# A transformer step on one core: rotating the homes of weight blocks, a later rotation end, an earlier mask

## The edit

Three things move. The three places in which A11, A21 and A12 are loaded and summed rotate from pair to pair (`place`, `home`), the last sum is written over A11 and not over A12 and is made right after the third product's lower half (before: after the fifth's), and the loads wait for other products accordingly. The end of the second rotation goes from ahead of the seventh product's lower half to the end of the pair, behind the next pair's `sums_next`. At the opening of the attention stage the mask's load goes ahead of the two loads of the kept block, and the first scores (`qk`, `qk_past`) go between the halves of the first opening product. Beside these, one wait of the first fast pair on TensorE moves from its second product to its third.

```diff
     blocks, o = at("blocks", [128, 4, KH * 128], F32, o)
-    blk = [blocks[:, place, :] for place in (2, 0, 3, 1)]
+    blk = [blocks[:, place, :] for place in (0, 2, 3, 1)]
...
-    BLOCK = (0, 0, None, 2, 1, 3, 1)
+    ROLE = (0, 0, None, 2, 1, 3, 0)
+
+    def place(v, role):
+
+        return 3 if role == 3 else (0, 2, 1)[((0, 2, 1).index(role) + v) % 3]
+
+    def home(v, n):
+
+        return place(v, ROLE[n])
...
         for v in range(1, FAST):
             sp.wait_ge(sp_lo, product(v - 1, 3) + 1)
-            load_block(PLAIN + v, 2)
+            load_block(PLAIN + v, 0, place(v, 0))
+            sp.wait_ge(sp_lo, product(v - 1, 4) + 1)
             sp.wait_ge(s_made, 4 * v)
-            load_block(PLAIN + v, 0)
+            load_block(PLAIN + v, 2, place(v, 2))
             sp.wait_ge(sp_lo, product(v - 1, 5) + 1)
-            load_block(PLAIN + v, 3)
+            load_block(PLAIN + v, 3, 3)
             sp.wait_ge(sp_lo, product(v - 1, 6) + 1)
-            load_block(PLAIN + v, 1)
+            load_block(PLAIN + v, 1, place(v, 1))
...
                 pool.wait_ge(st_mm, product(FAST - 1, 5) + 1)
+                pool.dma_start(mask[:, :], a["mask"]).then_inc(tabs_loaded, 16)
                 for n, dst in enumerate((hhi, hlo)):
                     pool.dma_start(dst[:, 0:KH, HALF:N], b12_d[n]).then_inc(b12_loaded, 16)
-                pool.dma_start(mask[:, :], a["mask"]).then_inc(tabs_loaded, 16)
...
             if v == 0:
                 pe.wait_ge(t_lo, 3 * KH)
-                pe.wait_ge(rope_b, 2 * PLAIN)
             if v >= 2:
                 pe.wait_ge(combined, 5 * (v - 2) + 5)
             step(1, b_, "T2", True)
+            if v == 0:
+                pe.wait_ge(rope_b, 2 * PLAIN)
             step(2, c_, "T1", True)
...
                 if i == 0 and k == 0:
-                    opening(0, 0, KT)
+                    opening(0, 0, KH)
                     pe.wait_ge(combined, 5 * FAST)
                     qk(i, 0)
                     qk_past(i, 0)
+                    opening(0, KH, KT)
...
         def sums_last(v):
 
-            vec.wait_ge(sp_lo, product(v, 4) + 1)
+            a11, a12 = place(v, 0), place(v, 1)
+            vec.wait_ge(sp_lo, product(v, 1) + 1)
             vec.wait_ge(s_made, 4 * v + 3)
-            nc.vector.tensor_tensor(blk[1], blk[1], blk[0], ALU.subtract).then_inc(s_made, 1)
+            vec.wait_ge(blk_loaded[a12], 16 * (PLAIN + v + 1))
+            nc.vector.tensor_tensor(blk[a11], blk[a12], blk[a11], ALU.subtract).then_inc(s_made, 1)
...
             fast_lo(v, 2)
+            sums_last(v)
...
             fast_lo(v, 4)
-            sums_last(v)
...
             fast_lo(v, 5)
-            if turns:
-                turn_end(NKV + 2 * before + 1)
             vec.wait_ge(s_made, 4 * v + 4)
             fast_lo(v, 6)
...
             if v + 1 < FAST:
                 fast_lo(v + 1, 0)
                 sums_next(v + 1)
+            if turns:
+                turn_end(NKV + 2 * before + 1)
```

More of the change, by code:

```diff
@@ L411, in sync_program, with load_block @@
             load(a["w_in"][d], *raw_use(G_Q, 1, U, 0, d))
-        def load_block(u, b):
+        def load_block(u, b, at_):
             d, h = NKV + 2 * u + b // 2, b % 2
-            sp.dma_start(blk[b], a["w_in"][d][:, KH * 128 * h:KH * 128 * h + KH * 128]).then_inc(blk_loaded[b], 16)
+            sp.dma_start(blk[at_], a["w_in"][d][:, KH * 128 * h:KH * 128 * h + KH * 128]).then_inc(blk_loaded[at_], 16)
         sp.wait_ge(h_lo, KT)
@@ L421, in sync_program @@
                     sp.wait_ge(sp_lo, 4 * (u - 1) + n + 1)
-                load_block(u, b)
+                load_block(u, b, b)
         for v in range(1, FAST):
             sp.wait_ge(sp_lo, product(v - 1, 3) + 1)
-            load_block(PLAIN + v, 2)
+            load_block(PLAIN + v, 0, place(v, 0))
+            sp.wait_ge(sp_lo, product(v - 1, 4) + 1)
             sp.wait_ge(s_made, 4 * v)
-            load_block(PLAIN + v, 0)
+            load_block(PLAIN + v, 2, place(v, 2))
             sp.wait_ge(sp_lo, product(v - 1, 5) + 1)
-            load_block(PLAIN + v, 3)
+            load_block(PLAIN + v, 3, 3)
             sp.wait_ge(sp_lo, product(v - 1, 6) + 1)
-            load_block(PLAIN + v, 1)
+            load_block(PLAIN + v, 1, place(v, 1))
         sp.wait_ge(st_mm, product(FAST - 1, 2) + 1)
@@ L1207, in sum_hi @@
         def sum_hi(v, n):
-            g, src = product(v, n), stmp[:, :] if n == 2 else blk[BLOCK[n]]
+            g, src = product(v, n), stmp[:, :] if n == 2 else blk[home(v, n)]
             act.wait_ge(s_made, 4 * v + {1: 3, 2: 1, 3: 2, 6: 4}[n])
@@ L1293, in scalar_program @@
                 fourth_hi(5)
-            block_hi(product(v, 4), 1, PLAIN + v)
+            block_hi(product(v, 4), place(v, 1), PLAIN + v)
             if v == 0:
@@ L1300, in scalar_program @@
             if v + 1 < FAST:
-                block_hi(product(v + 1, 0), 0, PLAIN + v + 1)
+                block_hi(product(v + 1, 0), place(v + 1, 0), PLAIN + v + 1)
         act.wait_ge(st_mm, product(FAST - 1, 1) + 1)
@@ L1638, in fast_lo @@
         def fast_lo(v, n):
-            lower(product(v, n), stmp[:, :] if n == 2 else blk[BLOCK[n]])
+            lower(product(v, n), stmp[:, :] if n == 2 else blk[home(v, n)])
         def form_sum(form, k, terms):
@@ L1709, in sums_first @@
         def sums_first(v):
-            u = PLAIN + v
-            vec.wait_ge(blk_loaded[2], 16 * (u + 1))
+            u, a21 = PLAIN + v, place(v, 2)
+            vec.wait_ge(blk_loaded[a21], 16 * (u + 1))
             vec.wait_ge(blk_loaded[3], 16 * (u + 1))
@@ L1715, in sums_first @@
                 vec.wait_ge(dense_mm, NKV + CREDIT)
-            nc.vector.tensor_tensor(stmp[:, :], blk[2], blk[3], ALU.add).then_inc(s_made, 1)
+            nc.vector.tensor_tensor(stmp[:, :], blk[a21], blk[3], ALU.add).then_inc(s_made, 1)
         def sums_next(v):
+            a11, a21 = place(v, 0), place(v, 2)
             vec.wait_ge(s_made, 4 * v + 1)
-            nc.vector.tensor_tensor(blk[2], blk[0], blk[2], ALU.subtract).then_inc(s_made, 1)
+            nc.vector.tensor_tensor(blk[a21], blk[a11], blk[a21], ALU.subtract).then_inc(s_made, 1)
             vec.wait_ge(s_made, 4 * v + 2)
-            nc.vector.tensor_tensor(blk[0], stmp[:, :], blk[0], ALU.subtract).then_inc(s_made, 1)
+            nc.vector.tensor_tensor(blk[a11], stmp[:, :], blk[a11], ALU.subtract).then_inc(s_made, 1)
         def sums_last(v):
-            vec.wait_ge(sp_lo, product(v, 4) + 1)
+            a11, a12 = place(v, 0), place(v, 1)
+            vec.wait_ge(sp_lo, product(v, 1) + 1)
             vec.wait_ge(s_made, 4 * v + 3)
-            nc.vector.tensor_tensor(blk[1], blk[1], blk[0], ALU.subtract).then_inc(s_made, 1)
+            vec.wait_ge(blk_loaded[a12], 16 * (PLAIN + v + 1))
+            nc.vector.tensor_tensor(blk[a11], blk[a12], blk[a11], ALU.subtract).then_inc(s_made, 1)
         def combine(v, n, out, in0, in1, step):
```

## The program it belongs to

```python
D_MODEL, SEQ, DEC_SEQ, PAST_LEN = 2048, 128, 512, 256
N_HEADS, N_KV_HEADS, HEAD_DIM, WINDOW = 16, 4, 128, 128
h = rmsnorm(x, n1g) * (1 + sc1) + sh1
u = h @ w_in                                   # (tokens, 2048) @ (2048, 9216)
glu_in, q, k, v, ga, gb = jnp.split(u, SPLITS, axis=-1)
conv_out = conformer_conv(glu_in, ...)         # a * sigmoid(gt), conv of width 31, norm, swish
att = latent_attention(rope_2d(q), rope_2d(k), v, ctx_k, ctx_v, sink)
#   valid = |qpos - kpos| <= 128; s_loc = where(valid, q k^T * scale, -1e30)
mixed = (sigmoid(ga) * conv_out + sigmoid(gb) * (att @ w_attn_out)) @ w_out
x = x + g1 * mixed                             # then 16 experts with capacity routing
```

## Baseline

| what | value |
| --- | --- |
| time, median of 3 runs (lowest, highest) | 3150.67 us (3148.2, 3152.05) |
| profiled execution: its own time, span | 3149.7 us, 3148.1 us |
| TensorE busy, VectorE busy, ScalarE busy | 2979.4, 2160.8, 1419.4 us |
| granted TensorE clock, mean | 0.98 |
| VectorE idle for the swap's DMA (`rbs<-rb`) from 225 to 470 us | 42.4 us in 13 waits, the longest 6.5 |
| lower half of a block on VectorE (L1633), a sum of blocks (L1716, L1721, L1723, L1729) | 1.22 us each |
| from issue to landing, 625 to 660 us: mask (192 KB); kept block, upper and lower (1,280 KB each) | 18.2 us; 10.4 and 18.6 us |

### Its profile

How to read it: one execution, slowest core, us unless ns; L and a number is a source line. 1 busy time by engine, 2 the same in 40 slices (tenths; PEclk the granted TensorE clock), 3 DMA queues, 4 the chain that set the end, 5 groups by cost and what they waited for, 6 DMA issues and landing times.

```text
span 3148.1 us, 50666 instructions
## 1 busy us (share of the span) xinstructions
PE 2979.4 (95%) x20058; PEld 2513.4 (80%) x20058; DVE 2160.8 (69%) x2392; ACT 1419.4 (45%) x1629; POOL 288.1 (9%) x448
## 2 busy tenths in 40 slices
PE   5999999989999999989999998699999999999995
PEld 4899989979999999989999998466666666666664
DVE  5767766656666666575144333899998999999995
ACT  3322223323333333333121222477777777777775
POOL 0011110011111111010011111000000000000000
PEclk9999999999999999999999999899999999999997
DMA  9544333364545454453345334899999999999994
GB/s 399 224 136 120 113 116 105 113 238 172 188 179 201 157 202 165 162 208 118 123 159 188 131 117 152 322 378 377 383 367 387 386 388 386 383 379 374 377 393 150
DMA packets 135493, 756.74 MB, mean 240 GB/s; under 512 B 17616, under 2 KB 32000, under 8 KB 60880
## 3 DMA queue, kind: packets, MB, share of 16 engines
q1 hardware_dynamic: 102992, 636.54, 52.9%
q0 software_dynamic: 32336, 117.83, 12.2%
HBM read 686.84 MB, written 60.91 MB: 238 GB/s over the span
## 4 chain that ended last, share of the span: by engine, by line
PE 72%; DVE 11%; DMA 7%; issue 5%; ACT 3%; POOL 1%; SPq 0%; DVEq 0%; ACTq 0%; POOLq 0%
PE pu L1095 24%; PE pu L732 10%; PE pu L733 10%; PE pu L734 10%; DVE elo L2203 4%; PE pt L711 2%; PE pt L913 2%; DMA raw<-in_w_ada 2%; ACT ehi L1472 2%; PE pu L814 2%; PE pu L816 2%; PE pu L817 2%; DMA rbs<-rb 1%; PE ps L883 1%; PE ps L891 1%
## 5 line engine op out<-in xcount | busy, mean ns | idle before, releaser
L2203 DVE TENSOR_TENSOR elo<-ering,ehi 128x2048 fp32r<-128x2048 f32 x384 | 874.6, 2288 | 108.4 <-ACT ehi L1472 104.0
L1472 ACT CAST ehi<-ering 128x2048 fp32r<-128x2048 f32 x384 | 731.5, 1912 | 239.6 <-PE pu L1095 239.4
L732 PE MATMUL pu<-hhi,whi 128*128 128x320 f32 x2144 | 680.8, 318 | 14.4 <-DVE hlo L1973 9.3
L734 PE MATMUL pu<-hhi,wlo 128*128 128x320 f32 x2144 | 664.6, 310 | 0.0
L733 PE MATMUL pu<-hlo,whi 128*128 128x320 f32 x2144 | 664.5, 310 | 0.0
L732 PEld LDWEIGHTS pu<-hhi,whi 128*128 128x128 f32 x2144 | 404.5, 189 | 23.5 <-issue 15.9
L733 PEld LDWEIGHTS pu<-hlo,whi 128*128 128x128 f32 x2144 | 404.6, 189 | 1.6
L734 PEld LDWEIGHTS pu<-hhi,wlo 128*128 128x128 f32 x2144 | 404.1, 188 | 0.0
L1095 PE MATMUL pu<-ehi,xhi 128*80 128x512 f32 x1024 | 322.1, 396 | 2.2 <-DVE elo L2203 0.2
L1095 PE MATMUL pu<-ehi,xlo 128*80 128x512 f32 x1024 | 320.6, 394 | 0.0
L1095 PE MATMUL pu<-elo,xhi 128*80 128x512 f32 x1024 | 320.2, 394 | 0.0
(11 more groups left out here) (368 smaller groups left out, 4511.1 us busy)
## 6 DMA issues: line engine op xcount, KB each, us to landing
ering<-in_w_experts SPq DMA_DIRECT2D x384, 1024.0 KB, 8.1
raw<-in_w_ada SPq DMA_DIRECT2D x96, 1024.0 KB, 8.1
blocks<-in_w_in SPq DMA_DIRECT2D x72, 512.0 KB, 4.4
raw<-in_w_in SPq DMA_DIRECT2D x34, 1024.0 KB, 4.9
raw<-in_w_attn_out SPq DMA_DIRECT2D x16, 1024.0 KB, 5.7
raw<-in_w_out SPq DMA_DIRECT2D x16, 1024.0 KB, 4.8
gates_tanh<-th POOLq DMA_DIRECT2D x32, 320.0 KB, 2.4
gl<-gates_tanh POOLq DMA_DIRECT2D x32, 320.0 KB, 3.5
```

Source lines behind the costliest of these rows:

```text
L732: nc.tensor.matmul(o, whi[:, dk, w:w + 128], hi[:, kt, cols], start=kt == 0, stop=False)
L734: last = nc.tensor.matmul(o, wlo[:, dk, w:w + 128], hi[:, kt, cols], start=False, stop=kt == kts - 1)
L1472: nc.scalar.copy(ehi[:, j % AHEAD, :], ering[:, slot, :]).then_inc(ex_hi, 1)
L2203: nc.vector.tensor_tensor(elo[:, j % AHEAD, :], ering[:, slot, :], ehi[:, j % AHEAD, :].bitcast(F32), ALU.subtract).then_inc(ex_lo, 1)
```

## Expected

TensorE, waiting for VectorE, was taken to bound the two stretches that change; 24 + 1.5 us from the pairs and 8 us from the opening make 33.5 us, giving 3117 us, range 3107 to 3131.

## On the chip

The edit hardly moved the run time (-0.29%).

The changed kernel takes 3142.39 us (median of 20 runs, 3139.28 to 3149.12); the kernel before took 3151.93 us in as many runs. The ratio is 0.9971, with a 95% interval of 0.9964 to 0.9978. So the change gains about 9.5 us, a little over a quarter of the 33.5 us that were forecast, and 3142 us lies above the range.

The account below looks back on a forecast made before the run.

Parts of the forecast that it names:

- 25.5 us from the pairs: In the pairs: 24 of 30.6 us lost over ten periods, plus 1.5 of 3.4 us ahead of the first pair's second product.
- 8 us from the opening: At the attention opening: TensorE stands 10.5 us for the mask; loaded first it lands some ten us sooner, counted as 8.
- the kept block is needed next, so I count 8 us: At the attention opening, after the earlier mask and the covered softmax: the kept block is the next need, gain 8 us.
- the 24 of the 30.6 us: First to eleventh fast pair: ten periods of 27.70 us, not 24.64, lose 30.6 us to stalls and clock; 24 us regained.
- The 1.5 of 3.4 us: TensorE's 3.4 us wait for the rotation ahead of the first pair's second product: 1.5 us of it is gained.
- no block arrives later than it is needed: In the pairs, with the second rotation's end behind the next pair's sums: no block comes too late; no size given.
- what stays: First rotation's end: its swap lands just before the fifth product's lower half, costing 0.7 us in each of eight pairs.
- 24.64 + 0.7 us: A pair's cost: 24.64 us is 168 matmuls back to back, once rotations are over; 0.7 us is the first rotation's end.
- Later stages: The stages after: full of matmuls, they simply start earlier; no gain of their own counted.
- The strongest way to slower: Third sum ahead of the fourth product's lower half delays it and the first swap 1.2 us a pair; opening gain lost: 3158 us.

## Afterwards

### Why the prediction was wrong

The forecast was 3117 us: 25.5 us from the pairs, 8 us from the opening. Measured were 3142.39 us against 3151.93 us. The direction was right, as the pairs gained more than the opening lost; the size was not, and the larger error is a wrong sign.

**The main cause: the opening costs about 8 us and does not gain 8.** With the pairs' part of the change alone (mask and first scores where they were) the kernel takes 3134.06 us (ratio 0.9945); with the opening's part alone on the kernel before, 3158.12 us (ratio 1.0021), where the kernel before took 3151.16 us in the same session. Put on top of the pairs' part, the opening's part costs 3142.39 - 3134.06 = 8.3 us. The forecast had it that the first maximum waits for the mask, that an earlier mask removes this wait, and that half an opening product covers the softmax. All of this came true: VectorE idled 14.7 us ahead of the first maximum and now idles 2.2 us. The step that failed is the next one: "the kept block is needed next, so I count 8 us". In the changed kernel TensorE shows no wait for the kept block. What comes next in VectorE's program, behind two softmaxes and ahead of the third maximum, is the convolution's first taps, and their rows (stored, queued behind the kept block, and read back, 2.5 MB) landed in the kernel before just as VectorE got there, at 666 us. That the tap idled only 0.17 us does not mean that the rows had long been there: it was a tie, a second limit as late as the first.

The early mask could gain nothing behind such a limit. With the weight loads held back by one more wait on SyncE, so that the rows come as fast as before, the changed kernel needs 2509.0 us from the last row's store to its end, against 2509.3 us in the kernel before. TensorE's wait of 10.5 us for the mask did not go away; it became one of 16.2 us for these taps.

**The loss on top is contention that the faster opening causes.** Two attention steps done early free the weight buffers early, so a load of 1,024 KB goes out 10 us behind the row's store and not 22, and two more while the rows are read. The store then takes 18.2 us and not 15.7, the two reads of the rows take 13.7 and 15.7 us from issue to landing and not 9.2 and 10.1, and their first use comes 35.4 us behind the store and not 27.3. Holding these loads until the rows are there brings 27.4 us back, with the mask still ahead of the kept block. That kernel took 3137.29 us: by the time alone 5.1 of the 8.3 us came back, and its 95% interval (0.9933 to 0.9969) overlaps that of the pairs' part alone (0.9928 to 0.9962).

Moving the taps out of the way does not avoid the loss: with the wait for the rows and the first eight taps behind the second unit's second softmax, the wait of 16.2 us is gone, but the time is 3141.75 us (3154.44 before, in that session), and ScalarE now stands 9.3 us for a store queued with the same read. Which of the opening's two edits, the earlier mask or the first scores between the halves, brings the loads forward was not taken apart.

The Trainium skill says on its page "DMA: Bandwidth & Descriptors", section "Issuing engines are not separate DMA queues", that DMAs started by different engines run on the same 16 DMA engines and interleave. The trace agrees: GpSimd's read of the rows took half as long again (15.7 and not 10.1 us) when SyncE's 2.10 MB went with it.

**The pairs: right in kind, too large by 7 to 8 us.** 25.5 us were forecast; the profiles show 18.3 us up to the last store, and the kernel with the pairs' part alone gains 3151.16 - 3134.06 = 17.1 us. That the second rotation's end was the cost, and that it fits where VectorE idled for ScalarE's cast, held: with the pairs' part alone, but this end put back where it was, the kernel takes 3148.73 us, so its place is worth 14.7 us; over the fast pairs VectorE's waits for the swap fall from 44.8 to 8.0 us.

The term that was too large is the 24 of the 30.6 us that ten periods lost: from the first pair's last sum to the eleventh's it is now (474.38 - 212.81) / 10 = 26.16 us a pair and not 27.70, a gain of 15.4 us (13.6 us in the profile of the pairs' part alone). The 1.5 of 3.4 us ahead of the first pair's second product held: 1.8 us stayed. The step that failed was "no block arrives later than it is needed", and with it the estimate of what stays (0.7 us a pair ahead of the fifth product). More than half of what TensorE still waits for lower halves in the pairs, 8.7 of 15.3 us, lies ahead of the second product of the second to tenth pairs. Once the seventh product's lower half is early, the next pair's first sum is early too, and waits for the later of its two blocks, A22 (the fourth of the pair's weights), which is asked for when the sixth product's lower half is made. VectorE's timeline after: the last sums of the first and the eleventh pair, and between them the first sums, an end of the second rotation and the last sums of two pairs:

```profile
212.81 1.22 DVE L1743 TENSOR_TENSOR blocks<-blocks 128x1024 f32<-128x1024 f32 x1
...
334.40 1.23 DVE L1727 TENSOR_TENSOR stmp<-blocks 128x1024 f32<-128x1024 f32 x1 [2.53 <-DMA blocks<-in_w_in]
...
339.47 0.82 DVE L1713 TENSOR_TENSOR rbs<-ra,rbs 128x640 f32<-128x640 f32 x1
340.75 1.22 DVE L1644 TENSOR_TENSOR blo<-blocks,bhi 128x1024 fp32r<-128x1024 f32 x1 [0.46 <-ACT bhi L1223]
...
345.15 1.22 DVE L1743 TENSOR_TENSOR blocks<-blocks 128x1024 f32<-128x1024 f32 x1
...
360.50 1.23 DVE L1727 TENSOR_TENSOR stmp<-blocks 128x1024 f32<-128x1024 f32 x1 [2.75 <-DMA blocks<-in_w_in]
...
371.25 1.21 DVE L1743 TENSOR_TENSOR blocks<-blocks 128x1024 f32<-128x1024 f32 x1
...
474.38 1.22 DVE L1743 TENSOR_TENSOR blocks<-blocks 128x1024 f32<-128x1024 f32 x1
```

and TensorE's timeline at that point, the first matmul of the second product:

```profile
342.12 0.39 PE L823 MATMUL ps<-t2hi,bhi 128*128 128x320 f32 x1 [1.00 <-DVE blo L1644]
```

The sixth of these pairs costs 371.25 - 345.15 = 26.1 us, where the forecast had 24.64 + 0.7 us. VectorE's waits for blocks ahead of the first sum went from 12.5 us (9 waits) to 28.6 us (15 waits); with the rotated places kept but the rotation's end put back they are 6.3 us (7 waits). That A22's arrival is what holds these pairs is read from the trace; no run loaded it sooner. The rotation's end no longer waits, and the lower half behind it still waits 0.46 us for ScalarE, so the new place is free.

**Later stages.** That they simply start earlier held: from the last row's store to the end it is 2509.3 us before and 2510.1 us with the pairs' part alone.

**The strongest way to slower** that was named, the last sum made earlier, cost nothing that can be told: with the rotated places and the earlier sum alone the ratio is 0.9994 (0.9985 to 1.0004). The forecast calls it the third sum, and does not say how 1.2 us a pair makes its 3158 us; that the opening alone measured 3158.12 us is a coincidence, with another cause.

### What to carry to other kernels

When a wait is to be removed, read on from it in the program of the engine that waits and write down the next two things it needs and when they land: a transfer that lands with no idle time to spare is a tie, and a tie caps the gain. In a stretch where the DMA engines are busy most of the time, work done sooner also asks for its next data sooner; ask which transfer on the critical path that data will delay, and hold it back if need be. A wait for a long transfer in the middle of an engine's program belongs behind the work that has a deadline: here moving one such wait was worth 14.7 us, with the rotated places in both kernels; without them it was not tried.

### What the runs showed of the hardware

Transfers on different queues slowed each other: 2.5 MB of rows took 10.1 us beside 0.21 MB of other traffic and 15.7 us beside 2.10 MB. A small store on the queue of that read was slowed by more: two stores of 64 KB issued while it ran took 13.6 us (median) from issue to landing in the changed kernel, where one issued near the read's end took 5.1 us in the kernel before. With the taps moved back, ScalarE waited 9.3 us for the buffer of such a store.

The stalls of the kernel before also cost clock. Three of its waits in the pairs, two long ones and a shorter one between them, in TensorE's timeline:

```profile
344.82 0.60 PE L814 MATMUL pu<-hhi,bhi 128*128 128x320 f32 x1 [3.87 <-DVE blo L1633]
...
400.70 0.39 PE L814 MATMUL pu<-hhi,bhi 128*128 128x320 f32 x1 [1.43 <-DVE blo L1633]
...
429.75 0.61 PE L814 MATMUL ps<-hhi,bhi 128*128 128x320 f32 x1 [3.11 <-DVE blo L1633]
```

Behind the first and the third the granted clock was 0.50, its lower level of 1.2 GHz, from 345 to 350 us and from 430 to 435 us, with TensorE busy throughout; from 351 and from 436 us it was 1.00 again, that is 2.4 GHz. Behind the second the matmul took 0.39 us and not 0.60. The length of the wait does not tell it all: after one of 1.97 us, at 260.6 us, the clock was 0.62 from 262 to 266 us. In the changed kernel the waits from 230 to 440 us are at most 1.1 us, and the clock over that stretch is 1.00, where it was 0.96; with the rotation's end put back and the other changes to the pairs kept it is 0.98. So the moved wait paid twice: for the stall, and for the slow matmuls behind it. How the 14.7 us divide between the two was not measured.
